# Transposes of the softmax, one gate projection, a SiLU and four small matmuls change places in a hybrid decoder layer

## What was changed

Nothing is added or removed; four things change places.

- In the head part, the `gatew` matmuls of group C come after six of the eight steps of the query projection in place of seven.
- In the tail part, TensorE does `probs(0)` right after `outputs(0)` and `right_side(1)`, and `gates(2)` between `right_side(1)` and `solve(1)`.
- ScalarE applies the SiLU to `stB` after it has copied the second half's transposed probabilities in place of before.
- VectorE copies the first half's transposed probabilities ahead of `rhs(1)` in place of after it.

```diff
                     pe.wait_ge(s["rk_out"], DONE(n))
-                    fill(G0, H, C_Q, 512, range(0, 7))
+                    fill(G0, H, C_Q, 512, range(0, 6))
                     pe.wait_ge(s["conv_ready"], DONE(n))
                     pe.wait_ge(s["a_ready"], DONE(n))
                     for k in range(4):
                         last = mm(M3[:, P * k:P * k + P], gatew[:, k, :], lu[:, k % 2, :], start=True, stop=True)
                     last.then_inc(s["lru_mm"], 1)
-                    fill(G0, H, C_Q, 512, range(7, KC)).then_inc(s["q_mm"], 1)
+                    fill(G0, H, C_Q, 512, range(6, KC)).then_inc(s["q_mm"], 1)
...
                     outputs(0).then_inc(s["s_mm"], 1)
-                    gates(2)
+                    pe.wait_ge(s["pn0"], DONE(n))
+                    probs(0, M3, M4).then_inc(s["pT0_mm"], 1)
                     pe.wait_ge(s["s_ready"], STEP(n, 1, 2))
                     right_side(1)
-                    pe.wait_ge(s["pn0"], DONE(n))
-                    probs(0, M3, M4).then_inc(s["pT0_mm"], 1)
+                    gates(2)
                     solve(1)
...
                     solved(1)
-                    act.wait_ge(s["ga_copied"], DONE(n))
-                    A(stB[:, :], stB[:, :], ACT.Silu).then_inc(s["ga_out"], 1)
                     act.wait_ge(s["pT1_mm"], DONE(n))
                     act.wait_ge(s["pv0_mm"], DONE(n))
                     A(PT[:, 0, :, :], M0[:, :].rearrange("p (k q) -> p k q", k=4), ACT.Copy).then_inc(s["pT1_act"], 1)
 
+                    act.wait_ge(s["ga_copied"], DONE(n))
+                    A(stB[:, :], stB[:, :], ACT.Silu).then_inc(s["ga_out"], 1)
                     act.wait_ge(s["gbc_mm"], DONE(n))
...
                     denominators(1, s["exp1"], s["den1"])
-                    rhs(1)
                     dve.wait_ge(s["pT0_mm"], DONE(n))
                     cp(PT[:, 1, :, :], M4[:, :].rearrange("p (k q) -> p k q", k=4)).then_inc(s["pT0_dve"], 1)
+                    rhs(1)
                     dve.wait_ge(s["pT1_mm"], DONE(n))
```

## What the kernel has to compute

```python
h = rmsnorm(x, lp["norm_pre"]) * (1.0 + scale_m[:, None]) + shift_m[:, None]
proj = h @ lp["w_in"]
qa, ka, va, ga, pb, gb, xc, gc = jnp.split(proj, IN_OFFSETS, axis=-1)
...
ya = swa_banded(q, k, v, lp["attn_sinks"]) * jax.nn.silu(ga)        # group A: attention, window 128
yb, ... = rwkv7_time_mix(pb, gb, shift_prev, wkv0, lp)              # group B: delta rule, * silu(gb)
yc, ... = rglru_mix(xc, gc, conv_buf, h0, pos0, lp)                 # group C: convolution, gates, scan, * silu(gc)
y = jnp.concatenate([ya, yb, yc], axis=-1) @ lp["w_out"]
x = x + gate_m[:, None] * rmsnorm(y, lp["norm_post"])
```

## The kernel as it stood

| | before |
|---|---|
| time, median of 3 | 2987.88 us (2978.52 to 2990.68) |
| time of the profiled execution | 2978.52 us, span 2976.7 us |
| TensorE matmul busy | 2796.4 us (94%), 28500 instructions |
| VectorE busy | 1710.6 us (57%) |
| ScalarE busy | 1259.4 us (42%) |
| GpSimd busy | 254.7 us (9%) |

### One profiled run, no edit

How to read it: one execution, slowest core, us unless ns; L and a number is a source line. 1 busy time by engine, 2 the same in 40 slices (tenths; PEclk the granted TensorE clock), 3 DMA queues, 4 the chain that set the end, 5 groups by cost and what they waited for, 6 DMA issues and landing times.

```text
span 2976.7 us, 70832 instructions
## 1 busy us (share of the span) xinstructions
PE 2796.4 (94%) x28500; PEld 2200.3 (74%) x28500; DVE 1710.6 (57%) x4581; ACT 1259.4 (42%) x2898; POOL 254.7 (9%) x357
## 2 busy tenths in 40 slices
PE   4899999999999999998649999999999999999986
PEld 3777778788777777786337777788887777777863
DVE  1566656556666666564415666565566666665644
ACT  0444444444444444443204444444444544444432
POOL 0001111011101011100000011110011010111000
PEclk8999999999999999999758999999999999999997
DMA  9100000000000000000470000000000000000001
GB/s 371 53 23 16 23 24 23 16 23 23 24 23 16 23 16 23 23 16 17 140 292 16 23 16 23 24 23 16 23 23 24 23 16 23 16 23 23 16 18 33
DMA packets 37126, 120.08 MB, mean 40 GB/s; under 512 B 13104, under 2 KB 16304, under 8 KB 36016
## 3 DMA queue, kind: packets, MB, share of 16 engines
q1 hardware_dynamic: 29136, 89.20, 8.4%
q10 hardware_dynamic: 7648, 26.04, 2.3%
HBM read 96.83 MB, written 18.41 MB: 39 GB/s over the span
## 4 chain that ended last, share of the span: by engine, by line
PE 89%; DVE 4%; issue 4%; DMA 3%; ACT 1%; POOL 0%; ACTq 0%; DVEq 0%; SPq 0%; POOLq 0%
PE G L438 32%; PE M L761 14%; PE G L433 9%; PE M L583 5%; PE M L429 4%; PE M L433 3%; PE M L596 3%; PE G L658 2%; DMA RA<-in_w_mod 2%; PE G L444 2%; PE G L429 1%; PE M L637 1%; PE M L564 1%; PE M L548 1%; PE M L571 1%
## 5 line engine op out<-in xcount | busy, mean ns | idle before, releaser
L438 PE MATMUL G<-hT,w_in 128*128 128x128 f32 x8192 | 1007.8, 279 | 3.6 <-ACT hT L920 3.6
L438 PEld LDWEIGHTS G<-hT,w_in 128*128 128x128 f32 x8192 | 954.3, 193 | 56.0 <-issue 42.5
L761 PE MATMUL M<-w_out,yT 128*128 128x512 f32 x1024 | 453.5, 596 | 6.3 <-DVE yT L1503 6.3
L761 PEld LDWEIGHTS M<-w_out,yT 128*128 128x128 f32 x1024 | 193.7, 192 | 225.6 <-issue 224.0
L433 PE MATMUL G<-w_in,hT 128*128 128x512 f32 (+1 forms) x1024 | 287.5, 434 | 0.0
L433 PEld LDWEIGHTS G<-w_in,hT 128*128 128x128 f32 x1024 | 149.6, 191 | 91.8 <-issue 91.8
L1360 DVE TENSOR_TENSOR Q<-Q,M 64x256 f32<-64x256 f32 x320 | 133.7, 418 | 109.6 <-PE M L596 106.4
L583 PE MATMUL M<-W 64*64 64x64 f32 x4608 | 163.3, 219 | 6.4 <-issue 6.4
L1154 POOL TENSOR_TENSOR RA<-RA,small 128x1024 f32<-128x1024 f32 x32 | 60.6, 1893 | 1213.1 <-DVE small L1417 1213.1
L583 PEld LDWEIGHTS M<-W 64*64 64x64 f32 x4608 | 149.2, 135 | 9.8 <-issue 9.8
L990 ACT ACTIVATE W<-M 64x512 f32<-64x512 f32 (+1 forms) x160 | 87.1, 544 | 112.4 <-PE M L583 111.4
(11 more groups left out here) (398 smaller groups left out, 4426.6 us busy)
## 6 DMA issues: line engine op xcount, KB each, us to landing
w_in<-in_w_in SPq DMA_DIRECT2D x2, 11520.0 KB, 32.6
xa<-in_x_prompt SPq DMA_DIRECT2D x16, 512.0 KB, 3.3
RA<-in_w_mod ACTq DMA_DIRECT2D x16, 512.0 KB, 6.9
W<-in_w_mod ACTq DMA_DIRECT2D x16, 512.0 KB, 6.8
w_out<-in_w_out SPq DMA_DIRECT2D x2, 4096.0 KB, 35.8
G<-in_x_prompt SPq DMA_DIRECT2D x16, 512.0 KB, 3.2
x_mid<-RA SPq DMA_DIRECT2D x16, 512.0 KB, 2.6
xa<-x_mid SPq DMA_DIRECT2D x16, 512.0 KB, 3.4
```

The source lines that it names most:

```text
L438: last = mm(out[0:width, :], Win[:, k, col:col + width], H[:, k, :], start=k == 0, stop=k == KC - 1)
L761: last = mm(o[:, :], yT[:, k, :], Wout[:, k, 512 * h:512 * h + 512], start=k == 0, stop=k == KC - 1)
```

## Forecast, written ahead of the run

The prediction took TensorE, busy 94% of the span, as the bound, so each unmet wait adds its full length: 26 + 12 + 11 = 49 us on 2988 us gives 3037 us. It predicted 3035 us, range 3015 to 3050 us.

## On the chip

| | before | after |
|---|---|---|
| time, median of 4 | 2983.79 us (2978.52 to 2990.68) | 3028.35 us (3026.64 to 3037.21) |
| span of the profiled execution | 2976.7 us | 3026.4 us |
| TensorE matmul busy | 2796.4 us | 2811.3 us |

A forecast was written before the change was run, and what follows sets the result against it.

The forecast's parts named there:

- Step 1: Tail, after outputs(0): TensorE waits at probs(0) for GpSimd's first scaling, 0.66 us plus 0.14 us signalling, 26 us over 32 tiles.
- Step 2: ScalarE's table load and first SiLU, now behind its copy, delay fill_rk by about 0.4 us in 30 tiles, 12 us.
- Step 3: Head: gatew weight load, one projection step earlier, waits about 0.8 us for the convolution in 14 tiles, 11 us.
- Step 4: Tail: new places of right_side(1), gates(2), solve(1) and VectorE's copy meet their inputs in time and give nothing back.
- The side that did not come: TensorE's small gaps close, some 13 us, with scaling and SiLUs in time: 2975 us; chance of over 0.5% faster 0.02.

## Review

### Why the prediction was right, and which terms were off

**The outcome.** The prediction was 3035 us, from a sum of three waits of 49 us; measured were 3028.35 us against 2983.79 us before, 44.6 us more. The main cause of the slowdown is the move of `gates(2)` away from between `outputs(0)` and `probs(0)`: made alone, with VectorE's copy, it took the kernel from 2984.8 to 3007.75 us, and each tile grew by 0.71 us. With half of `gates(2)` put back in that place and the rest of the new tail kept, the kernel took 2986.57 us against 2985.56 us. Over the 30 steps from tile to tile inside the two layers, this move adds 21.8 us, the later SiLU of `stB` alone 9.7 us and the earlier `gatew` matmuls alone 10.2 us; all together added 41.3 us. TensorE is the engine that sets the length of a tile, so work that it does while an input is being made is free cover, and the same work done after the wait is not.

**Step 1: TensorE stands for GpSimd's first scaling, 0.8 us in 32 tiles, 26 us.** The mechanism was right. GpSimd's scaling of 1.9 us begins 1.2 us before `outputs(0)` is over. The size was a little too large: 0.71 us by the tile's period, 21.8 us over the 30 steps or 22.7 us in 32 tiles. The wrong part was the 0.14 us put down for signalling, which came from no row: in the kernel after, the scaling ended at 646.96 and the transposes started at 647.01, 0.05 us later, as in every other tile.

**Step 2: the table load and the first SiLU stand ahead of the gates' SiLU, 0.4 us in 30 tiles, 12 us.** Right, and again a bit large: 0.32 us a tile and 9.7 us in the run with this edit alone, whose time was 2995.77 against 2984.8 us. ScalarE had been idle before the copy of the second half's probabilities, and the load and the SiLU had lain in that time. Behind the copy they lie on the way to the release of `G0`, which the next projection needs. Of the 1.84 us that they take there, 1.32 us fell into time in which ScalarE had been idle behind the copy as well, and in the kernel before TensorE had gone on 0.31 us after the end of the gates' SiLU; so a sixth of the moved work shows. The second SiLU started 0.53 us after the first, not after its full 0.63 us, which is part of the difference. The signalling was as put down here: the gates' SiLU ended at 657.55 and TensorE went on at 657.70. On the load, the Trainium skill, "ScalarE: Activation LUTs", section "What ACT_TABLE_LOAD costs", gives 1283 ns plus about 1380 ns of drain. This case's trace agrees with the first, 1.28 us, and not with the second: the copy before the load ended at 655.13, the load started at 655.14, and the SiLU followed at 656.44, 0.02 us after it. The measurement decides, and a switch costs 1.3 us here.

**Step 3: the convolution is late behind a turn of the loop, 0.8 us in 14 tiles, 11 us.** Right. With the earlier `gatew` matmuls alone every second period up to the last turn of the loop grew from 81.86 to about 82.7 us and the others stayed, 10.2 us over the 30 steps; the time was 3000.88 against 2984.8 us, of which about 6 us lie outside the steps. Only 12 of the 14 tiles lie behind a turn of the loop, though; the other two are the first tiles of the layers. In the tiles behind a turn VectorE stands about 2 us before its first instruction, waiting for nothing that the trace shows. The Trainium skill, "Runtime: NRT & Kernel Launch", section "Instruction fetch mechanics", says that a taken branch to a target outside the fetched window costs a stall for the fetch. The trace agrees: VectorE's pause of 1.85 to 2.06 us stands at each of the 12 turns and at no odd tile. The transfers in the trace of the kernel before show a fetch there too: at each of the 12 turns a packet of the instruction queue `q14` starts about 0.1 us before VectorE falls idle and takes 0.42 to 0.57 us, and none starts around the first instruction of an odd tile. That this queue is VectorE's is inferred from these times, and why the pause is three to five times as long as the packet stays open.

**Step 4: the other new places meet their inputs in time.** This held for the changed kernel, for `right_side(1)` by luck, for a reason that the prediction did not see. VectorE's new state, which `right_side(1)` needs, is also late; it was hidden only because TensorE stood for GpSimd first. With three quarters of the scaling left out of the changed kernel (3022.98 against 3028.35 us) the wait for GpSimd was gone, but TensorE then stood 0.35 us for the state, and the tile got only 0.30 of the 0.71 us back. So the slower of two inputs costs 0.71 us, and the other alone costs what is left, 0.41 us.

**The side that did not come.** A faster kernel would have needed TensorE's two small gaps of 0.2 us a tile to close, with all inputs in time. They did not close: the one that waits for VectorE's product is 6.8 us before and after, the other 6.4 us. GpSimd's scaling did not come in time.

About 3 us of the measured 44.6 us lie outside the 30 steps from tile to tile. The last tile of each layer holds the wait for GpSimd once more, 1.4 us for both. The first tiles hold some: with the earlier `gatew` matmuls alone their weight loads stood 1.11 and 1.20 us for the convolution, against 0.72 and 0.32 us before. The rest is smaller than the spread of the runs. Part of that spread lies in the waits for the transfers of `w_mod` at the beginning of the layers, 65.4 us in the kernel after, 68.3 us before and up to 82.2 us in the other runs; what sets them was not followed up.

### What to carry to other kernels

On an engine that is busy throughout, read each independent block of work as cover for the inputs that are needed behind it, and before moving it list every input, not only the latest, that becomes ready while it runs. A shorter block in the right place can do as well as a long one: 1.0 us ahead of the transposes and 1.0 us ahead of the solve hid what 2.0 us and the transposes had hidden. On an engine with idle time the same holds for what lies in the gap: a table load and an activation of 1.9 us that cost nothing before a copy cost 0.32 us a tile after it.

### What the runs showed of the hardware that was not expected

From the end of one engine's instruction to the start of the one that waits for it, the time was not the same everywhere: 0.05 us from GpSimd's scaling to TensorE's transposes, 0.06 us from VectorE's last copy of the convolution to the `gatew` matmuls, and 0.15 us from ScalarE's SiLU to the next projection and from VectorE's new state to `right_side(1)`. VectorE paused about 2 us at each turn of the hardware loop, 12 times and 23.3 us in all in the kernel before, while TensorE went on without a gap there. In the kernel before, the pause cost TensorE's matmuls nothing; it began to cost when the convolution, which ends about 4 us after the pause, was asked for 0.86 us earlier.
